# Pairs 0 to 6: a projection unit divided around the weighing, five chunks ahead and three behind

## The edit

In pairs 0 to 6, a step other than 0 that has a single unit of 512 columns now does chunks 0 to 4 of it before the weighing and chunks 5 to 7 behind it. These are steps 1, 3, 4, 6, 7, 9, 10, 12, 13, 15, 16 and 18. All else, on the other engines too, stands as it was.

```diff
                     if s == 14:
                         pe.wait_ge(row_done, i + 1)
-                    for j, g, c0, c1 in pieces(s, last) if s else []:
-                        project(i, j, g, c0, c1)
+                    parts = pieces(s, last) if s else []
+                    divided = not last and len(parts) == 1 and parts[0][1] < NG - 1
+                    for j, g, c0, c1 in parts:
+                        project(i, j, g, c0, 5 if divided else c1)
                     if last and s in OUT_CHUNKS:
                         out_products(*OUT_CHUNKS[s])
                     if s == 0:
                         pe.wait_ge(st_lo, i * LO_PER + 5)
                     weigh(i, s)
+                    if divided:
+                        project(i, parts[0][0], parts[0][1], 5, KC)
```

## The computation

```python
z = u_lat @ w_in                        # B, C, X, G of the convolution; Q, K, V, gate of the attention
y_a = z[B] * _dwconv(z[C] * z[X], w_conv, 1) * silu(z[G])
def row_block(r):                       # one row of queries against 8 x 16 keys, and 256 context keys
    s_win = einsum("bqhd,brqjhd->bhqrj", q_r, k_win) + bias
    s_ctx = einsum("bqhd,bkhd->bhqk", q_r, k_ctx)
    p = softmax(concatenate([s_win, s_ctx], -1))
    return einsum(p_win, v_win) + einsum(p_ctx, v_ctx)
y_b = attention * silu(z[BG])
y_lat = concatenate([y_a, y_b], -1) @ w_out
```

## The kernel as it stood

| | |
|---|---|
| median of three | 2285.62 us |
| profiled execution | 2285.15 us, span 2283.4 us |
| PE busy, whole span | 2230.2 us (98%) |
| PE busy, 300 to 400 us of the span | 99.70% |
| PE busy, 500 to 600 us of the span | 98.76% |
| DVE busy, whole span | 1515.5 us (66%) |
| ACT busy | 1174.5 us (51%) |
| granted clock of PE | 1.00 in the loop of pairs |

### One profiled run, no edit

How to read it: one execution, slowest core, us unless ns; L and a number is a source line. 1 busy time by engine, 2 the same in 40 slices (tenths; PEclk the granted TensorE clock), 3 DMA queues, 4 the chain that set the end, 5 groups by cost and what they waited for, 6 DMA issues and landing times. The chain is left out here.

```text
span 2283.4 us, 33490 instructions
## 1 busy us (share of the span) xinstructions
PE 2230.2 (98%) x11996; PEld 1900.2 (83%) x11996; DVE 1515.5 (66%) x2432; ACT 1174.5 (51%) x1720; POOL 350.1 (15%) x238
## 2 busy tenths in 40 slices
PE   6999999999999999999998999999999999999998
PEld 4888888888888888888887888878888888887787
DVE  4676675765857757667567536668677867787755
ACT  4534435345344453444435334467876787678211
POOL 0232231332323323223131030000000000000000
PEclk9999999999999999999999999999999999999999
DMA  7111221111212211122215566311111111113621
GB/s 298 48 56 41 67 63 67 55 53 58 60 35 71 71 64 55 42 67 62 67 37 163 174 194 178 116 39 57 55 47 57 55 65 47 56 56 129 219 76 65
DMA packets 146665, 187.50 MB, mean 82 GB/s; under 512 B 50520, under 2 KB 109144, under 8 KB 143448
## 3 DMA queue, kind: packets, MB, share of 16 engines
q1 hardware_dynamic: 138888, 166.67, 23.1%
q10 hardware_dynamic: 7632, 18.88, 2.2%
HBM read 155.62 MB, written 29.88 MB: 81 GB/s over the span
## 5 line engine op out<-in xcount | busy, mean ns | idle before, releaser
L1413 PE MATMUL ps<-u_hi,w_hi 128*128 128x512 f32 (+1 forms) x1464 | 532.9, 364 | 0.0
L1413 PE MATMUL ps<-u_hi,w_lo 128*128 128x512 f32 (+1 forms) x1464 | 519.1, 355 | 0.0
L1413 PE MATMUL ps<-u_lo,w_hi 128*128 128x512 f32 (+1 forms) x1464 | 518.1, 354 | 0.0
L1413 PEld LDWEIGHTS ps<-u_hi,w_lo 128*128 128x128 f32 x1464 | 276.4, 189 | 39.9
L1413 PEld LDWEIGHTS ps<-u_lo,w_hi 128*128 128x128 f32 x1464 | 277.2, 189 | 35.0
L1413 PEld LDWEIGHTS ps<-u_hi,w_hi 128*128 128x128 f32 x1464 | 276.7, 189 | 35.3
L750 ACT ACTIVATE probs<-probs,neg_max 128x640 f32<-128x640 f32 (+1 forms) x160 | 122.8, 768 | 242.2 <-DVE neg_max L1096 242.2
L2370 PE MATMUL ps<-u_hi,o_w_hi 128*128 128x512 f32 (+1 forms) x616 | 227.7, 370 | 1.9 <-ACT final_gate_row L2027 1.9
L2370 PE MATMUL ps<-u_hi,o_w_lo 128*128 128x512 f32 (+1 forms) x616 | 227.2, 369 | 0.0
L2370 PE MATMUL ps<-u_lo,o_w_hi 128*128 128x512 f32 (+1 forms) x616 | 227.1, 369 | 0.0
L1115 DVE TENSOR_TENSOR pv_low<-ps,pv_low 64x256 f32<-64x256 f32 x160 | 66.7, 417 | 227.5 <-ACT pv_low L761 226.0
(11 more groups left out here) (261 smaller groups left out, 4532.9 us busy)
## 6 DMA issues: line engine op xcount, KB each, us to landing
w_stage<-in_w_even SPq DMA_DIRECT2D x63, 512.0 KB, 3.8
o_w_raw<-in_w_odd SPq DMA_DIRECT2D x48, 512.0 KB, 3.8
ada_piece<-in_w_ada SPq DMA_DIRECT2D x20, 1024.0 KB, 5.9
y_raw<-y_scratch SPq DMA_DIRECT2D x40, 512.0 KB, 6.2
wout_raw<-in_w_out SPq DMA_DIRECT2D x16, 512.0 KB, 5.8
y_scratch<-h_backward SPq DMA_DIRECT2D x16, 512.0 KB, 3.3
final_w_raw<-in_w_out SPq DMA_DIRECT2D x8, 1024.0 KB, 11.1
final_y_raw<-y_scratch SPq DMA_DIRECT2D x15, 512.0 KB, 4.8
```

The lines of the kernel that those rows point to most:

```text
L1413: last = nc.tensor.matmul(ps[:, bank(j, g), 0:t - f], w[:, slot, c * P:(c + 1) * P], x[:, c, f:t], start=(c == 0 and n == 0), stop=(c == K ...
```

## On the chip

Slower: a run takes 3.3% more time than it did.

The changed kernel takes 2361.22 us (2361.05 to 2362.12, four runs) against 2285.35 us before (2284.52 to 2286.74, four runs): ratio 1.0332, 95% interval 1.0320 to 1.0344. The same 33490 instructions run.

A forecast was written before the change was run, and what follows sets the result against it. PE was taken to set the pace, 98 to 99.7% busy; waits for DVE's low part summed as 0.9 + 1.8 + 0.6 + 2.2 + 1.3 + 0.9 = 7.7 us a pair, 54 us for seven: 2339 us, range 2322 to 2354.

The forecast's parts named there:

- steps 10, 12, 15 and 18: Divided steps of each pair: the low part misses the earlier weighing by little, together some 0.9 us.
- steps with time to spare: Divided steps 1, 7, 13 and 16: said to have slack, so no loss was counted.
- step 5: Undivided step that already waits for DVE: the 0.6 us by which the weighing came earlier isn't given back.
- step 9: Divided step: low part ends at 764.14 against a weighing at about 762.8, so 1.3 us of wait a pair.
- step 6: Divided step: low part ends at 745.64 against a weighing at 743.41, so 2.2 us of wait a pair.
- Steps 3 and 4: Divided steps: PE waits 0.9 us, then 1.8 us, for the low part, the second including 0.6 us from the earlier weighing.
- All other steps: Rest of each pair: no loss counted; of the divided ones, 1, 7, 13 and 16 were said to have slack.
- The earlier weighing brings no gain: Bank freed and read sooner by ScalarE and DVE, but DVE is held before the tight steps: no gain counted.
- The way to the other side: DVE's stretched operations fall elsewhere, low parts are ready in time, earlier waits vanish: about 2280 us; faster given 3%.

## Afterwards

### Why the direction was right and the size was not

The main cause of the slowdown is that PE now reaches the weighing of a step before DVE has the low part of the turned probabilities. Its waits for that low part went from 7.2 to 59.2 us. This was forecast and holds: with only the steps divided whose low part had lain ready for over 2 us, the kernel took 2290.2 us instead of 2361.2; with all twelve divided but one chunk behind instead of three, 2299.3 us; with DVE relieved of two taps of the convolution, 2326.0 us.

The forecast added up 7.7 us a pair, 54 us in all, and gave a range to 2354 us; measured were 75.9 us. Its sum failed in these terms: steps 10, 12, 15 and 18 were put at 0.9 us a pair and took 2.85; the granted clock and the steps with time to spare were put at nothing and took about 8 and 3 us in all; and step 5 was put at 0.6 us lost and gained 0.2. Below, what a step loses is its time in the changed kernel less its time before, as a mean of the seven pairs.

- **The four steps said to miss by little (10, 12, 15, 18), put at 0.9 us a pair together.** They lose 0.54, 1.11, 0.07 and 1.13 us, 2.85 in all. This is the largest miss, 14 us over seven pairs. The forecast shows no rows for them, and its own reading gives more: before, in steps 12 and 18, the weighing started 1.11 and 0.96 us behind the low part. Taking 2.05 us away leaves a miss of 0.9 and 1.1 us. In step 10 the low part had lain ready for 2.29 us; but step 9 ahead of it is divided too, so that its weighing (0.59 us) no longer stands behind its unit, and 0.35 us are missing. The forecast names this for steps 4 and 5 alone.
- **The clock, not in the sum.** Behind the wait of 2.15 us in step 6 PE's granted clock fell to half for 3.41 us in four of seven pairs, 1.6 us each. With the unit of step 6 left whole there was none in the seven pairs, although waits up to 1.7 us stayed, and the kernel took 2339.7 us: 14 us less for the wait, 6.3 for the clock in the pairs. One more stretch at half clock stands in the profile after the loop, 1.4 us behind a wait of 1.85 us that the kernel before has too, there without a fall of the clock. In all about 8 us. The page "TensorE: Matmul & The Clock Gate" of the Trainium skill says, in its section "What's actually happening", that the clock is gated by how busy PE has been; the stretch before the fall, 3.35 us busy of 5.50, agrees. Why three pairs with the same wait kept full clock stays open.
- **Steps 3 and 4, put at 0.9 + 1.8 us.** Measured 1.04 and 2.01. Right within 0.2 us.
- **Step 5, put at 0.6 us lost.** It became 0.20 us shorter. The forecast held that this step "already waits for DVE" and so would lose the 0.59 us of the weighing ahead of it. But before, DVE was held by its own normalisation and came 0.8 us late to the unit of step 4; in the changed kernel it idles for 1.16 us and takes the unit as soon as PE has summed it, so that PE's wait shrank from 0.62 to 0.41 us. This miss of 0.8 us a pair, 5.6 us, went the other way and hid a part of the shortfall; that was luck.
- **Step 6, put at 2.2, and step 9, put at 1.3 us.** 2.05 (without the clock) and 1.54 us. Right within 0.25 us.
- **All other steps, put at nothing.** 0.5 us a pair: 0.03 to 0.07 us in each divided step with time to spare, and 0.05 to 0.15 in the undivided steps 2, 14 and 17. It is 3.3 us in the seven pairs.
- **The earlier weighing brings no gain.** It was so; only step 5 became shorter, for the reason above.
- **The way to the other side, that DVE's stretched operations would fall elsewhere.** They didn't: the same DVE addition ahead of the low part of steps 3, 9, 12, 15 and 18 took 1.66 to 1.74 us before and after. But the mechanism is there. When ScalarE read the weighing's result before it split the next weights, the addition took 0.28 us, the waits of steps 3, 9, 12 and 18 went and the changed kernel took 2318.3 us. The page "SBUF — State Buffer" of the Trainium skill, section "SBUF: two separate sides", says that a DVE operation with two SBUF inputs and a GpSimd operation that reads SBUF exclude each other for the whole instruction. The trace agrees: of two neighbours beside the same split of GpSimd (441.19 to 443.60 us of the changed kernel) the one that reads PSUM and SBUF took its usual 0.42 us, and the one with both inputs in SBUF was stretched, from 442.00 to 443.74 us.

### What to carry to other kernels

Work that stands between a producer's trigger and its consumer is cover. Before any of it is moved behind the consumer, read for each step how long the operand lay ready before it was used: a step loses what is moved less that time. For steps 3, 6, 9, 12 and 18 this gives 0.9, 2.0, 1.4, 0.9 and 1.1 us, and 1.0, 2.05, 1.5, 1.1 and 1.1 were measured. Where the step ahead is divided as well and the producer's chain starts at the end of that step's unit, the consumer's own time (0.59 us) comes on top: 1.8 and 0.35 us for steps 4 and 10, measured 2.0 and 0.54. Every step needs this; the small ones together weighed more here than the largest. Look also whether the producer was late for its own reasons before, as in step 5: then some of the loss is given back. Count a wait of PE at its idle entry plus about 0.27 us, and look what the clock does behind the longest one. The chain that feeds the consumer may be short of something cheap: here a change of ScalarE's order was worth 43 us under the new order, 8 of them from the clock; under the old order it was not measured.

### What was not expected of the hardware

- A wait of PE of 2.15 us, after waits of 0.8, 1.7 and 0.4 us in the 25 us before it, was followed in four of seven pairs by 3.41 us at half the granted clock. Waits of 1.7 us in the pairs were followed by none, in step 4 of the changed kernel, with step 6 left whole and with ScalarE's order changed. But behind the loop a wait of 1.85 us was followed by such a stretch in the changed kernel and by none in the kernel before, so no length of a wait parts the two cases here.
- Idle entries of PE understate a wait: 1.68 us in the list were 1.84 us between starts, and the five products behind it took 0.70 instead of 0.59 us.
- A DVE addition of 64x128 elements takes 0.28 us alone and 1.74 us when a GpSimd operation of 2.41 us is under way; the order of two ScalarE operations ahead of it decided which. It is not only operations with two tensors in SBUF: the first tap of the convolution in step 5, which multiplies one such tensor by a scalar, took 2.43 us beside the same split and 0.35 us away from it (two timelines of the changed kernel).

```profile
464.69 2.40 POOL L639 TENSOR_TENSOR w_lo<-w_stage,w_hi 128x1024 fp32r<-128x1024 f32 x1 [0.85 <-ACT w_hi L703]
```

```profile
464.81 2.43 DVE L1079 TENSOR_SCALAR conv_out<-conv_in,conv_w 128x256 f32<-128x256 f32 x1
```
